# GpSimd waits in each group of gathers until the pair just issued has landed

### Which function is being tuned?

```python
def _peer(xn, peer_wq, peer_keys, peer_u, peer_v):
    ...
        top_s, pos = lax.top_k(cand_s, PEER_TOPK)
        e = jnp.take_along_axis(cand_i, pos, axis=-1)
        g = jax.nn.softmax(top_s, axis=-1).astype(xc.dtype)
        u = peer_u[e]
        h = jax.nn.gelu(jnp.einsum('cd,chkd->chk', xc, u))
        return jnp.einsum('chk,chkd->cd', g * h, peer_v[e])
    ...
```

### What was edited?

After the fourth and the eighth pair of u of a group, and after the fourth and eighth pair of v in the last stretch that gathers only v into the slots of v, GpSimd waits until that pair has landed before it goes on. The first group of u, the pairs of v that go ahead of the main loop and the last eight pairs are as before. In the main loop the count that it waits for stands in a register of its own.

```diff
--- before.py
+++ after.py
@@ -53,6 +53,7 @@
 SHARE_BEFORE = (1, 3, 5, 7)
 BATCHES = 8
 PAIR_IN = 2 * 16
+DRAINED = (BATCHES // 2 - 1, BATCHES - 1)
 ETOP = 16
 NGATE = 2 * KD
 CC = 4
@@ -2778,6 +2779,8 @@
             pool.wait_ge(experts_ready, 2)
             for m in range(BATCHES):
                 fetch_u(1, m, BATCHES + m + 1)
+                if m in DRAINED:
+                    pool.wait_ge(u_in[m], 2 * PAIR_IN)
             for m in (2, 4):
                 first_v(m)
             pool.wait_ge(experts_ready, 3)
@@ -2785,8 +2788,12 @@
                 fetch_u(2, m, 2 * BATCHES + m + 1)
                 if m in (0, 2, 4):
                     first_v(5 + m // 2)
+                if m in DRAINED:
+                    pool.wait_ge(u_in[m], 3 * PAIR_IN)
             group_count = pool.alloc_register("group_count")
             v_group_count = pool.alloc_register("v_group_count")
+            u_landed = pool.alloc_register("u_landed")
+            pool.reg_mov(u_landed, 4 * PAIR_IN)
             pool.reg_mov(group_count, 4)
             pool.reg_mov(v_group_count, 2)
             pool.reg_mov(u_count, 3 * BATCHES + 1)
@@ -2800,15 +2807,22 @@
                     for m in range(BATCHES):
                         next_v((1 + i) % 3, m)
                         next_u(i % 3, m)
+                        if m in DRAINED:
+                            pool.wait_ge(u_in[m], u_landed)
+                    pool.reg_add(u_landed, u_landed, PAIR_IN)
             g = TT * NH - 1
             pool.wait_ge(v_named, g - 1)
             pool.wait_ge(experts_ready, g + 1)
             for m in range(BATCHES):
                 fetch_v((g - 2) % 3, m, (g - 3) * BATCHES + m + 1)
                 fetch_u(g % 3, m, g * BATCHES + m + 1)
+                if m in DRAINED:
+                    pool.wait_ge(u_in[m], (g + 1) * PAIR_IN)
             pool.wait_ge(v_named, g)
             for m in range(BATCHES):
                 fetch_v((g - 1) % 3, m, (g - 2) * BATCHES + m + 1)
+                if m in DRAINED:
+                    pool.wait_ge(v_in[m], g * PAIR_IN)
             pool.wait_ge(v_named, g + 1)
             for m in range(BATCHES):
                 pool.wait_ge(u_free, (g + 1) * BATCHES + m + 1)
```

### What did one profiled run look like?

How to read it: one execution, slowest core, us unless ns; L and a number is a source line. 1 busy time by engine, 2 the same in 40 slices (tenths; PEclk the granted TensorE clock), 3 DMA queues, 4 the chain that set the end, 5 groups by cost and what they waited for, 6 DMA issues and landing times.

```text
span 1260.6 us, 13029 instructions
## 1 busy us (share of the span) xinstructions
PE 1039.8 (82%) x4236; PEld 675.0 (54%) x4236; DVE 770.5 (61%) x1708; ACT 410.8 (33%) x764; POOL 885.4 (70%) x827
## 2 busy tenths in 40 slices
PE   7999999999999999768985875957758768479495
PEld 6889788888888967757332321322323223133132
DVE  4466344566797786558775673746736736647246
ACT  5456656444437563113112121211202201213051
POOL 6966487999996893555766766667667657667664
PEclk9999999999999989879997878979779779689699
DMA  7633255555554426786999989889899999899987
GB/s 272 200 134 140 96 163 187 185 192 178 198 202 166 157 112 255 288 340 245 385 357 348 398 337 411 342 340 407 339 387 361 342 365 379 336 369 392 384 323 310
DMA packets 89727, 356.80 MB, mean 283 GB/s; under 512 B 9680, under 2 KB 9808, under 8 KB 82384
## 3 DMA queue, kind: packets, MB, share of 16 engines
q0 software_dynamic: 73728, 268.47, 55.3%
q1 hardware_dynamic: 15520, 86.15, 19.6%
q10 hardware_dynamic: 432, 1.57, 0.3%
HBM read 355.10 MB, written 1.05 MB: 283 GB/s over the span
## 4 chain that ended last, share of the span: by engine, by line
PE 29%; DVE 23%; issue 22%; POOL 11%; another core or an unknown queue 9%; ACT 2%; DMA 2%; DVEq 0%; POOLq 0%; SPq 0%; ACTq 0%
DVE u_row L2510 11%; POOL w_lo L2678 8%; PE bank L903 7%; PE bank L1359 5%; PE bank L905 3%; PE bank L738 3%; PE bank L740 3%; PE bank L739 3%; POOL u_row L2727 2%; POOL v_row L2727 2%; PE bank L825 2%; PE bank L1278 1%; PE bank L1233 1%; PE bank L830 1%
## 5 line engine op out<-in xcount | busy, mean ns | idle before, releaser
L1359 PE MATMUL bank<-v_row,diag 128*128 128x512 f32 x928 | 462.4, 647 | 166.7 <-issue 135.2
L2678 POOL TENSOR_TENSOR w_lo<-raw,w_hi 128x512 fp32r<-128x512 f32 (+1 forms) x280 | 367.5, 1355 | 80.7 <-ACT w_hi L1498 80.6
L1359 PEld LDWEIGHTS bank<-v_row,diag 128*128 128x128 f32 x928 | 188.0, 205 | 440.7 <-issue 402.7
L2727 POOL DMA_INDIRECT v_row<-peer_v_dram,expert_of_v x240 | 230.2, 959 | 158.7 <-remote 81.3
L2510 DVE CUSTOM_DVE_ANT_0 u_row<-u_row,bank 128x1024 f32<-128x1024 f32 x256 | 301.9, 1214 | 55.6 <-issue 38.8
L2727 POOL DMA_INDIRECT u_row<-peer_u_dram,expert x256 | 245.0, 957 | 114.9 <-issue 71.1
L1793 ACT ACTIVATE diag<-consts,mixw 128x128 f32<-128x128 f32 x256 | 77.9, 388 | 505.4 <-remote 295.7
L1498 ACT ACTIVATE w_hi<-raw 128x2048 fp32r<-128x2048 f32 x71 | 135.8, 1912 | 74.9 <-PE bank L740 29.1
L903 PE MATMUL bank<-hT_high_and_low,w_hi 128*128 128x512 f32 x352 | 124.8, 399 | 0.0
L905 PE MATMUL bank<-hT_high_and_low,w_lo 128*128 128x256 f32 x352 | 98.8, 281 | 0.0
L903 PEld LDWEIGHTS bank<-hT_high_and_low,w_hi 128*128 128x128 f32 x352 | 66.1, 188 | 16.6 <-POOL w_lo L2678 0.5
(11 more groups left out here) (300 smaller groups left out, 1470.9 us busy)
## 6 DMA issues: line engine op xcount, KB each, us to landing
raw<-stream_dram SPq DMA_DIRECT2D x74, 1024.0 KB, 4.9
u_row<-peer_u_dram,expert POOLq DMA_INDIRECT x256
v_row<-peer_v_dram,expert_of_v POOLq DMA_INDIRECT x240
raw_late<-stream_dram SPq DMA_DIRECT2D x3, 1024.0 KB, 5.0
raw_late<-stream_dram SPq DMA_DIRECT2D x4, 512.0 KB, 6.1
residual<-x_in_dram SPq DMA_DIRECT2D x2, 512.0 KB, 4.7
out_dram<-residual SPq DMA_DIRECT2D x4, 256.0 KB, 2.2
consts<-consts_in_dram SPq DMA_DIRECT2D x1, 840.0 KB, 11.8
```

The costliest lines, as they stand in the source:

```text
L1359: ins = mm(accs[half][:, :], diag[:, 2 * m + i, :], row[:, half * 512:(half + 1) * 512], start=False, stop=True, skip_group_check=True)
L2678: ins = nc.gpsimd.tensor_tensor(w_lo[r][:, cols], source[:, cols], w_hi[r][:, cols].bitcast(F32), ALU.subtract)
L2727: nc.gpsimd.indirect_dma_start(rows[2 * m + i][:, :], None, table_in, bass.IndirectOffsetOnAxis(ap=named[:, b, 2 * m + i:2 * m + i + 1], a ...
```

### What were the times without the change?

| what | value |
|---|---|
| time, median of 3 runs | 1267.39 us (1264.34 to 1267.98) |
| profiled execution, its own time | 1263.13 us |
| span of that profile | 1260.6 us |
| PE busy | 1039.8 us (82%) |
| DVE busy | 770.5 us (61%) |
| POOL busy | 885.4 us (70%) |
| gathers issued on POOL | 256 of u, 240 of v, 16 of v into the slots of u |
| queue of the gathers | 268.47 MB, 55.3% of 16 engines' span |
| all DMA | 356.80 MB, mean 283 GB/s |

### What was expected?

The prediction took the gathers to bound the kernel from 640 us on: 27 waits of 5 us, 135 us, against about 77 us removed, make 58 us more, a little hidden. It forecast 1322 us, 8 times in 10 between 1268 and 1372.

### Did it help?

New time over old: 1.0775, so slower.

The changed kernel takes 1362.64 us (median of 10 runs, 1360.91 to 1368.44) against 1264.57 us for the kernel before (10 runs, 1261.59 to 1272.68): ratio 1.0775, 95% interval 1.0752 to 1.0798, 98 us more.

What follows compares the result with a forecast made beforehand.

Steps and rivals of the forecast that it cites:

- The stage is bound by the gathers: From 640 us on the gathers bind, GpSimd issuing one per 1.25 us; TensorE and VectorE have slack and follow.
- The waits take the unnamed stalls away: GpSimd's idle times ending on "remote", 77.6 us in 15 waits between 600 and 1225 us, vanish because the queue empties sooner.
- a full queue: Reading of the 6.5 us stall: GpSimd stops until nearly everything outstanding has landed.
- One wait costs 5 us: After 16 gathers about 3.5 are outstanding, needing 4.4 us at 415 GB/s, with the landing's signal about 5.
- 27 of 32 waits count: Four to six of the 32 new waits lie where GpSimd waits anyway, leaving 27 times 5 us, 135 us.
- 77 us come off: The unnamed GpSimd stalls removed, about 77 us, are set against 135 us of new waits: 58 us more.
- The way to a faster kernel, a wait of 2.5 us because little is outstanding: 27 waits of 2.5 us with all unnamed stalls gone give about 1257 us; chance of faster 0.13.
- The way to 1370 us, the unnamed stalls staying beside the waits: Unnamed stalls come after a fixed number of gathers and stay, time nearer 1370 us; no chance of its own given.

### Why was the prediction right on the direction and short on the size?

The forecast was 1322 us: 27 waits of 5 us each, less 77 us of stalls that go, make 58 us more than before, and a little of that was to be hidden. The changed kernel took 1362.6 us, inside the stated 1268 to 1372 but near its upper end.

The main cause of the 98 us: a wait on the pair just issued lets the DMA queue of the gathers run dry, and each time GpSimd stands 6.3 us, 6.0 us over the usual 0.3. After the 55th gather there are 29 such gaps, 183 us in all. In the kernel before there were 13 unnamed stalls there, idle times of GpSimd whose release the profile doesn't name, 76 us in all. The 55th gather is issued at the same time in both kernels and the last one 99.0 us later, as the timeline shows, before and then after:

```profile
590.55 0.94 POOL L2727 DMA_INDIRECT u_row<-peer_u_dram,expert  x1 [0.30 <-issue]
...
1246.65 0.95 POOL L2727 DMA_INDIRECT u_row<-peer_v_dram,expert_of_v  x1 [0.30 <-issue]
```

```profile
590.26 0.94 POOL L2728 DMA_INDIRECT u_row<-peer_u_dram,expert  x1 [6.17 <-DMA u_row<-peer_u_dram,expert]
...
1345.62 0.94 POOL L2728 DMA_INDIRECT u_row<-peer_v_dram,expert_of_v  x1 [0.30 <-issue]
```

With as many waits at the same places, but each on a pair issued eight gathers earlier (four where only u or only v is gathered), the kernel took 1260.9 us against 1263.5 for the kernel before; with one wait on the pair just issued in a group 1285.0, with two 1362.6, with four 1536.0 (one execution).

- **The stage is bound by the gathers: right.** In the changed kernel VectorE and PE wait for landings, as these two groups of its page show (line, engine, operation, tiles, count | busy us, mean ns | idle before, releaser):

```profile
L1360 PE MATMUL bank<-v_row,diag 128*128 128x512 f32 x928 | 484.6, 674 | 247.3 <-DMA v_row<-peer_v_dram,expert_of_v 242.0
L2511 DVE CUSTOM_DVE_ANT_0 u_row<-u_row,bank 128x1024 f32<-128x1024 f32 x256 | 301.5, 1218 | 342.9 <-DMA u_row<-peer_u_dram,expert 340.6
```

  PE's 242.0 us of that idle time and VectorE's 340.6 us end on gathers of v and u. Neither engine does more work than before, so they are not where the time went. What limits the gathers has two sides that no run separates: GpSimd issues one per 1.25 us, which is 419 GB/s, and the transfers reach 415 GB/s.
- **The waits take the unnamed stalls away: right.** Before, the 13 stalls lasted from 3.3 to 6.7 us; with waits every 16 gathers none is left. With the waits on an earlier pair they were back, 12 of over 3 us. Why they go is another matter: the reason given, a full queue that now empties sooner, is not what the trace shows of them (see the end of this section).
- **One wait costs 5 us: the step that fell short.** It was reckoned as 3.5 gathers outstanding, 4.4 us at 415 GB/s, and 0.6 us for the landing's signal, a figure for which the prediction names no row. The backlog is right: in the burst of 16 gathers that ends at 734.87 us, 1.86 MB, 3.5 gathers, move after the last issue. But they take 5.1 us, because the last 1.1 us run at 194 GB/s, and from the last bytes at 740.0 us to the next issue, at 741.36 us, it takes 1.4 us and not 0.6. Over all 29 a gap is 6.3 us, 6.0 over the usual 0.3, not 5.
- **27 of 32 waits count: nearly right.** It was 29. The first three are hidden: they stand 6.33, 5.37 and 6.17 us, yet the 55th gather goes out no later, because before the change GpSimd stood 16.91 us for VectorE there.
- **77 us come off: right.** In the kernel before the 13 stalls and five small idle times after the 55th gather made 83.0 us, 77.6 over the usual 0.3 each. The sum with measured terms: 29 times 6.02 is 174.6, and two idle times of 1.6 us add 2.6; less 77.6 that is 99.6 us. The forecast, 135 less 77, was 58. The size of the gap makes 30 us of what was missing, the two places 10.
- **The way to a faster kernel, a wait of 2.5 us because little is outstanding: not so.** With a wait after each 8 gathers the gap was still 6.1 us on average, after 16 it was 6.3, after 32 mostly 7.1 to 7.6; even after 4 it was 4.7 to 5.5 us. The gap grows far less than the burst: part of it, like the 1.4 us from the last bytes to the next issue, needs no backlog.
- **The way to 1370 us, the unnamed stalls staying beside the waits: not so either.** The stalls went; the gaps were larger. That the time came near 1370 is chance, and by the prediction's own terms this way comes to 1267 and 135, about 1402 us.

What the unnamed stalls are: the prediction took them for a full queue, in which GpSimd waits until nearly everything has landed. The trace of the kernel before points elsewhere. All 13 stand before the first gather of a pair of v, where GpSimd waits for `v_free`, the count of slots that PE has emptied; a full queue could stop it before any gather. In 12 of the 13 PE's matmuls had by then ended for exactly three pairs more than the one whose slots were needed, in the last for two, and on the needed pair itself they had ended 9 to 36 us before GpSimd went on. Yet the trace has the last three or four updates of `v_free` bunched together, 0.1 us apart, right before GpSimd goes on: at 789.98, 790.12, 790.21 and 790.30 us for the gather at 790.75 us, and in all 13 the last of them 0.1 to 0.5 us ahead. So as far as the trace shows, the stall is a wait for slots of v whose release reaches GpSimd late. In the changed kernel PE had ended for six pairs more than the needed one at most of the waits, which fits that no such stall came there. Why it comes late stays open: the trace keeps only 99 of the 118 updates, and no run changed the slots alone.

### What carries over to other kernels?

A wait of the issuing engine on the transfer that it has just issued costs a full round, from the last bytes through the signal to the first bytes of the next transfer, and in a stage bound by transfers that is paid every time, with little regard to the length of the burst: here mostly 6 to 7.6 us each. If something must hold the issuer back, let it wait on a transfer issued several steps earlier; here a wait on a pair issued eight gathers earlier cost nothing (1260.9 us against 1263.5). A wait that is put in to avoid a stall pays only if all the waits together stand for less time than the stalls did: count and price both before trying. And before a stall without a name is taken for a full queue, look at which semaphore the program waits for at that place.

### What did the runs show of the hardware that was not expected?

- The gap after a wait was 6.1 us for bursts of 8 gathers, 6.3 us for 16 and mostly 7.1 to 7.6 us for 32: it follows the length of the burst only weakly.
- After each run-dry the transfers were slow for some 8 us more: in the changed kernel 262, 317, 295 and 334 GB/s in the four stretches of 2 us from 717 to 725 us, against 415 from 727 us on, although GpSimd issued a 512 KB gather each 1.25 us (419 GB/s) all the while. That is 2.2 us of the 5.9 us by which a period of 16 gathers, 26.15 us, is longer than its 8.4 MB take at 415 GB/s.
- In the kernel before, updates of the semaphore by which PE frees slots of v appear in the trace in bunches of three or four, 0.1 us apart, just before GpSimd ends an unnamed stall, though by the trace PE's matmuls had ended up to 36 us earlier.
- The same wait on one semaphore shows up in the profile under three releasers, "issue", a DMA and PE; the idle time before the gather is sound, the name is not.
